# Order of the 32-slot and 64-slot matmuls within a pass of a mixture-of-experts kernel

### What does this kernel compute?

```python
D_MODEL, SEQ, N_EXPERTS, TOP_K, D_FF_EXPERT = 1024, 256, 8, 2, 3584

def swiglu(h, w_gate, w_up, w_down):
    return (jax.nn.silu(h @ w_gate) * (h @ w_up)) @ w_down

def moe_swiglu(h, w_router, w_gate, w_up, w_down):
    logits = jnp.einsum('bsd,de->bse', h, w_router).astype(jnp.float32)
    top_val, top_idx = lax.top_k(logits, TOP_K)
    gates = jax.nn.softmax(top_val, axis=-1)
    combine = jnp.sum(jax.nn.one_hot(top_idx, N_EXPERTS, dtype=jnp.float32) * gates[..., None],
                      axis=-2).astype(h.dtype)
    out = jnp.zeros_like(h)
    for e in range(N_EXPERTS):
        out = out + combine[..., e:e + 1] * swiglu(h, w_gate[e], w_up[e], w_down[e])
    return out
```

### What was edited?

In wide experts each gate and up pass runs the 32-slot matmuls of all eight row blocks, and then the 64-slot matmuls of all eight; each down pass does the same over all its 16 or 12 row blocks. The 64-slot experts keep their order. The transposes of the chunk before, which stood between the two groups of a gate pass, now stand between its 32-slot and its 64-slot part; in the up pass the wait for the SiLU, the gather and the second scatter stand there too, and the first scatter and the turning of the gates come after six row blocks of 64-slot matmuls, as before.

```diff
--- before.py
+++ after.py
@@ -1953,13 +1953,13 @@
                 wait_loaded(pe, x, q)
                 return ring[slot_of(x, q)]
 
-            def project(x, kind, c, ks):
+            def project(x, kind, c, ks, part):
 
                 xt = xT[x % 2 if isinstance(x, int) else 0]
                 main, extra = (G_MAIN, G_EXTRA) if kind == "gate" else (U_MAIN, U_EXTRA)
                 w, rows = CHUNKS[c] // 4, CHUNKS[c] // (2 * P)
-                if wide(x):
-                    for k in ks:
+                if part == "extra":
+                    for k in ks if wide(x) else ():
                         piece = weights_of(x, piece_no(x, kind, c, k))
                         for j in range(4):
                             sums, of_j = extra[j * EXTRA:(j + 1) * EXTRA, 0:w], piece[:, j * w:(j + 1) * w]
@@ -1970,7 +1970,7 @@
                             last = mm(sums, xt[:, k, MAIN:CAP], of_j, start=(k == 0), stop=(k == KD - 1))
                             if k == KD - 1:
                                 last.then_inc(extra_full, 1)
-                for k in ks:
+                for k in ks if part == "main" else ():
                     piece = weights_of(x, piece_no(x, kind, c, k))
                     for s in range(2):
                         for j in range(2):
@@ -1987,8 +1987,7 @@
                     if wide(x) and not (isinstance(x, int) and wide_before(x) == 0):
                         pe.wait_ge(y_extra_ready, wide_before(x))
                 blocks = 2 * DOWN[c]
-                for first in range(0, blocks, blocks // 2):
-                    ks = range(first, first + blocks // 2)
+                for ks in (range(blocks),):
                     if wide(x):
                         each = blocks // 4
                         for k in ks:
@@ -2052,21 +2051,25 @@
                             pe.wait_ge(xT_back, x + 2)
                         if not alone and x:
                             pe.wait_ge(added, (x - 1) * 4 + 2)
-                    project(x, "gate", c, FIRST_K)
+                    project(x, "gate", c, range(KD), "extra")
+                    if not wide(x):
+                        project(x, "gate", c, FIRST_K, "main")
                     if before is not None:
                         turn_acts(*before)
-                    project(x, "gate", c, SECOND_K)
+                    project(x, "gate", c, range(KD) if wide(x) else SECOND_K, "main")
                     if before is not None:
                         sum_down(*before)
                     elif not (isinstance(x, int) and x == 0):
                         pe.wait_ge(aT_turned_ready, n)
-                    project(x, "up", c, FIRST_K)
+                    project(x, "up", c, range(KD), "extra")
+                    if not wide(x):
+                        project(x, "up", c, FIRST_K, "main")
                     pe.wait_ge(main_silu, n + 1)
                     if c == 0 and not alone and x < EXPERTS - 1:
                         gather(x + 1)
                     if c and not alone and x:
                         scatter(x - 1, 1)
-                    project(x, "up", c, SECOND_K[0:2])
+                    project(x, "up", c, range(6) if wide(x) else SECOND_K[0:2], "main")
                     if c == 0 and not alone and x:
                         if x < EXPERTS - 1:
                             pe.wait_ge(xT_front, x + 2)
@@ -2074,7 +2077,7 @@
                         scatter(x - 1, 0)
                     if c:
                         turn_gates(x)
-                    project(x, "up", c, SECOND_K[2:])
+                    project(x, "up", c, SECOND_K[2:], "main")
                 if alone or x == LAST:
                     turn_acts(x, 1)
                     if not alone:
```

### Where does the old version spend its time?

How to read it: one execution, slowest core, us unless ns; L and a number is a source line. 1 busy time by engine, 2 the same in 40 slices (tenths; PEclk the granted TensorE clock), 3 DMA queues, 4 the chain that set the end, 5 groups by cost and what they waited for, 6 DMA issues and landing times. The chain is left out here.

```text
span 1260.4 us, 17477 instructions
## 1 busy us (share of the span) xinstructions
PE 1208.4 (96%) x7294; PEld 643.2 (51%) x7294; DVE 314.8 (25%) x526; ACT 257.5 (20%) x431; POOL 40.2 (3%) x74
## 2 busy tenths in 40 slices
PE   4999999998998999999999999999999989999996
PEld 3887888886887434343334334333434333433332
DVE  4586555546584200000101011001010010101102
ACT  4475334435462000000000000010000001000001
POOL 2200000000310000000000000000000000000000
PEclk9999999998998899999999999999999999999999
DMA  8527655514656789999999999999999999999994
GB/s 313 187 68 247 220 200 200 180 43 163 201 218 274 265 341 365 403 423 418 423 419 424 417 418 425 417 423 423 419 415 420 423 424 419 423 418 415 422 423 173
DMA packets 86413, 419.47 MB, mean 333 GB/s; under 512 B 6784, under 2 KB 29584, under 8 KB 63808
## 3 DMA queue, kind: packets, MB, share of 16 engines
q1 hardware_dynamic: 84224, 412.05, 81.6%
q0 software_dynamic: 2112, 6.33, 1.6%
HBM read 417.30 MB, written 1.05 MB: 332 GB/s over the span
## 5 line engine op out<-in xcount | busy, mean ns | idle before, releaser
L1977 PE MATMUL bank<-ring,xT 128*64 128x384 f32 (+1 forms) x2048 | 400.9, 543 | 0.1
L1977 PEld LDWEIGHTS bank<-ring,xT 128*64 128x64 f32 x2048 | 141.6, 137 | 248.6 <-issue 246.7
L2010 PE MATMUL bank<-ring,aT_main 128*64 128x512 f32 x896 | 197.4, 594 | 0.2 <-DMA ring<-in_w_down_e 0.2
L2010 PEld LDWEIGHTS bank<-ring,aT_main 128*64 128x64 f32 x896 | 62.8, 137 | 125.2 <-issue 124.1
L1970 PE MATMUL bank<-ring,xT 128*32 128x384 f32 (+1 forms) x1024 | 106.0, 547 | 4.5 <-DMA ring<-in_w_gate_e 3.2
L1496 DVE TENSOR_TENSOR facc<-facc,bank 128x512 f32<-128x512 f32 x28 | 19.2, 688 | 307.9 <-PE bank L1928 307.9
L1579 PE MATMUL bank<-hi,eT_hi 128*128 128x512 f32 x176 | 70.4, 400 | 1.7 <-DVE eT_lo L1333 1.7
L1583 PE MATMUL bank<-hi,eT_lo 128*128 128x512 f32 x176 | 68.8, 391 | 0.0
L1582 PE MATMUL bank<-lo,eT_hi 128*128 128x512 f32 x176 | 68.7, 390 | 0.0
L1970 PEld LDWEIGHTS bank<-ring,xT 128*32 128x32 f32 x1024 | 29.1, 109 | 68.8 <-issue 60.7
L1461 DVE COPY xT<-bank 128x384 f32<-128x384 f32 x8 | 4.5, 558 | 217.6 <-PE bank L1902 217.6
(11 more groups left out here) (239 smaller groups left out, 1260.6 us busy)
## 6 DMA issues: line engine op xcount, KB each, us to landing
ring<-in_w_down_e SPq DMA_DIRECT2D x40, 2048.0 KB, 24.5
ring<-in_w_gate_e SPq DMA_DIRECT2D x64, 1024.0 KB, 19.4
ring<-in_w_up_e SPq DMA_DIRECT2D x64, 1024.0 KB, 22.0
ring<-in_w_gate_e SPq DMA_DIRECT2D x64, 768.0 KB, 23.0
ring<-in_w_up_e SPq DMA_DIRECT2D x64, 768.0 KB, 19.1
ring<-in_w_down_e SPq DMA_DIRECT2D x32, 1024.0 KB, 20.3
raw<-in_w_gate_d SPq DMA_DIRECT2D x11, 1024.0 KB, 5.2
raw<-in_w_up_d SPq DMA_DIRECT2D x11, 1024.0 KB, 7.8
```

The source lines that it names most:

```text
L1977: last = mm(main[s][j * MAIN:(j + 1) * MAIN, 0:w], xt[:, k, 0:MAIN], piece[:, (2 * j + s) * w:(2 * j + s + 1) * w], start=(k == 0), stop=( ...
L2010: last = mm(D_MAIN[j * MAIN:(j + 1) * MAIN, :], aT_main[:, a:a + MAIN], piece[:, (k % 2) * D + j * BK:(k % 2) * D + (j + 1) * BK], start=( ...
```

### What were the times without the change?

| what | value |
|---|---|
| time, median of 3 runs | 1261.52 us (1261.16 to 1261.69) |
| profiled execution | 1262.33 us |
| its span | 1260.4 us |
| mean granted TensorE clock | 0.985 |
| PE busy (TensorE matmuls) | 1208.4 us, 96% |
| DVE (VectorE) / ACT (ScalarE) / POOL (GpSimd) busy | 314.8 / 257.5 / 40.2 us |
| read from HBM | 417.30 MB |
| rate from 529 us to 1217 us, slices of 21.5 us | 412 to 428 GB/s |
| PE waits for weights, expert stage | 3.2 us gate, 0.5 us up, 0.2 us down |

### Did it help?

The edit cost 0.58% of the run time.

| what | before | after |
|---|---|---|
| time, median of 8 runs each | 1262.61 us (1261.16 to 1264.99) | 1268.54 us (1266.57 to 1275.38) |
| ratio | | 1.0058, 95% interval 1.0040 to 1.0076 |
| profiled execution, its span | 1262.33, 1260.4 us | 1267.46, 1265.7 us |
| first 32-slot matmul to the end of the span | 839.7 us | 844.7 us |
| PE busy | 1208.4 us | 1201.7 us |

The kernel became slower by 0.58% by the ratio, about 7 us. The medians differ by 5.9 us, and the two traces account for 5.0 us, all in the expert stage. (The stage before it is untouched, and its length varies by a few microseconds from one profile to the next.

The account below looks back on a forecast made before the run. The prediction took the expert stage as limited by weight transfers and TensorE almost in balance. Delayed work +7, switches -2 and slack -1.5 gave +3.5 to +4 us, a lower clock perhaps 1 to 2 more: 1265 us, range 1257 to 1271 us.

Parts of the forecast that it names:

- the direction: Whole kernel: slower, at chance 0.53, against faster 0.25 and within 0.2% 0.22.
- almost in balance: Expert stage: a row block arrives every 2.5 us; TensorE needs 1.79 us in a 64-slot expert, 2.73 us in a 96-slot one.
- The size of the delay: Last 96-slot expert: four blocks' 64-slot work, 7.1 us, no longer fills the wait and is left for afterwards; +7 us.
- The forecast's eighth landing: Start of the last 96-slot expert: at 1025 us the eighth row block lands 17.5 us later.
- Held slots: First expert: slots held 3.8 us longer, about cancelling its own saving in when transfers become continuous.
- only one place was named: TensorE runs out of blocks at the start of the last 96-slot expert, idle 3.2 us before the change.
- Savings of the switches: Wide experts: one return trip between the shapes removed in each of 24 passes, some 0.3 us a pass, 7 us in all.
- the forecast had 2: Behind the empty ring at 1020 us: about 2 us of the switch savings count at the end.
- 1.5 us of slack: Behind the last 96-slot expert's wait: hardly any TensorE slack, 1.2 us idle in 1230 to 1240 us; -1.5 in the sum.
- a lower clock: In the longer wait for blocks: a lower clock could add 1 to 2 us.
- 7 - 2 - 1.5: End of the kernel: +7 delayed work, -2 switches, -1.5 slack, giving +3.5 to +4 us.

### Why the direction was right and which of its terms were not

Times "by the common start" are counted in each trace from the first 32-slot matmul, where the expert stage begins. The visits are those of the eight experts; the first, third, fifth and seventh have 96 slots.

**What sets the end.** The forecast said that TensorE and the transfers are almost in balance: 64-slot experts use blocks faster than they arrive and 96-slot experts only partly refill the ring. That held. Transfers run at a DMA share of 1.01 and 420 GB/s from 540 to 1225 us in both kernels, while TensorE's busy time in that stretch fell from 680.9 to 670.5 us. The Trainium skill, "DMA: Bandwidth & Descriptors", section "Where 436 GB/s comes from", gives about 435 GB/s as the ceiling of the SBUF ports and 425 GB/s for one transfer of 16 MB; the trace's 420 GB/s lies just below both. The same section says that for transfers between HBM and SBUF a limit of about 358 GB/s on the HBM side binds; here it did not, and the measurement decides.

**Main cause.** The change put the 32-slot matmuls of all eight row blocks ahead of the first 64-slot matmul. Where few blocks are in the ring, the last of the eight lands late, and the 7.0 us of 64-slot work on the first four blocks, which used to fill the wait, is left for after it. Shown by three measurements; the expert stage is read from one profiled execution of each kernel. Changing only the first gate and the first up pass of the last 96-slot expert, two passes of 24, made the kernel 0.45% slower (0.28 to 0.62%) and its expert stage 4.1 us longer. Putting these two back in the changed kernel brought it from 0.58% (0.40 to 0.76%) to 0.23% (0.07 to 0.39%) above the kernel before, and the stage from +5.0 to +0.9 us. With half-size weight loads, so that no block was ever late, the changed order was 8.2 us faster than the old one. In the trace the 64-slot work of the seventh visit's gate pass begins at 1044.00 us, behind the eighth landing, where before it began at 1031.46 us, behind the fourth.

**The size of the delay: the number right, in part by luck.** The forecast had 7 us at the seventh visit, for the 64-slot work of four blocks left until all eight had landed; by the common start the second chunk of this visit is 7.0 us later. But the first gate and up pass changed by themselves delay it by 4.9 us: 4.1 us by the start of the down pass, and 0.8 us in the up pass. A part of the delayed work is made up for, which the forecast left out: the 32-slot matmuls of three of the last four blocks (3 x 0.89 = 2.7 us) used to follow that work and now run in the wait. An estimate from these rows, 7.0 - 2.7 = 4.3 us, is near the 4.1 us. The other 2.1 us come with the change to the other visits, 1.5 us of them with the first visit's alone: in the changed kernel the eighth gate block was taken 2.3 us later by the common start than with the two passes changed alone. So a term taken too large and one taken for nothing met at 7. The forecast's eighth landing, 17.5 us after 1025 us, was late too: two blocks were there at 1023.45 us, the third at 1025.96, and the changed kernel took the eighth at 1040.80.

**Held slots cancel against savings: wrong.** The forecast let the longer hold of slots in the first expert cancel against that expert's own savings. With only the first visit changed, its passes were shorter, but the transfers moved less, the second chunk of the seventh visit began 1.5 us later and the expert stage came out 1.4 us longer. That the transfers fall behind is shown by the bytes: 0.9 MB less by 530 us in the changed kernel, 2.1 us at 420 GB/s. How much of it reaches the end is not settled: the medians there give a ratio of 1.0008 (0.9997 to 1.0018). The shift fits what is left in the stage when late passes are put back, +0.9 us with the seventh visit's and +1.3 us with those of the third, fifth and seventh: TensorE there waits 1.2 us in the eighth visit for a down piece, where it waited 0.2 us before. That it is the whole of the rest was not shown.

**Where blocks are short: only one place was named.** The forecast had TensorE short of blocks only at the seventh visit. The trace after has waits in the first chunks of the third, the fifth and the seventh, 14.5 us in place of 3.9 us. The third and the fifth had none before. In the fifth TensorE now takes five gate blocks without a wait and the last three as they land: enough stock for a group of four and not for eight. By the common start the distance from the kernel before grew by 4.6 us in the third visit and 7.2 us in the fifth. It did not spoil the sum, because TensorE, had it come earlier, would have waited at the seventh visit: with the first gate and up passes of all three visits put back it waited there 5.9 us, and the kernel, 0.16% above the one before, was not clearly faster than with the seventh visit's alone put back, 0.23%.

**Savings of the switches: the price right, the count too low.** The forecast took 0.3 us for each return trip between the shapes, one in each of 24 passes, 7 us in all. The price is 0.27 us in a gate pass. But an up pass ran in three groups before, of four, two and two row blocks, as the first expert's shows in the trace before:

```profile
441.85 3.64 PE L1970 MATMUL bank<-ring,xT 128*32 128x512 f32 x32
...
456.15 1.92 PE L1970 MATMUL bank<-ring,xT 128*32 128x512 f32 x16
...
461.59 1.93 PE L1970 MATMUL bank<-ring,xT 128*32 128x512 f32 x16
```

So an up pass loses two return trips, and the stage 32, not 24. Where blocks are never late, the up passes of the first expert became 0.58 and 0.43 us shorter, its gate and down passes 0.27 to 0.30 us, and the stage 8.2 us. The Trainium skill, "TensorEngine Tiling (Array Packing)", section "Key Properties", says that a change of tiling mode drains the engine; the trace agrees in so far as a gate pass with two changes fewer is 0.27 us shorter with the same matmuls. From the second chunk of the seventh visit to the eighth visit's first down pass 1.3 us of the savings count, where the forecast had 2.

**Slack and clock.** The forecast had 1.5 us of slack at the end, and 1 to 2 us of possible extra for a lower clock. It read the slack from the 1.2 us of idle time in 1230 to 1240 us. That idle time is no slack: it is a wait for VectorE's activations, behind TensorE's own last matmuls, and it is as long after the change. Before:

```profile
1215.29 3.65 PE L2010 MATMUL bank<-ring,aT_main 128*64 128x512 f32 x16 [0.24 <-DMA ring<-in_w_down_e]
1233.44 1.07 PE L2026 MATMUL bank<-ident,acts_main 128*128 128x128 f32 x6 [1.25 <-DVE acts_main L1474]
```

and after:

```profile
1238.66 1.07 PE L2025 MATMUL bank<-ident,acts_main 128*128 128x128 f32 x6 [1.25 <-DVE acts_main L1474]
```

The slack lay earlier in the eighth visit, where the kernel before was held up by landings of a down piece and of up blocks. From the first down pass to the scatter behind it the changed kernel takes 0.8 us less. The clock falls in both kernels at the hole of the seventh visit, to 0.87 in one stretch of 10 us before and 0.83 after, so there it adds nothing that was not there. The forecast's 7 - 2 - 1.5 gives 3.5 us; measured, 7.0 - 1.3 - 0.8 gives 4.9 us, against 5.0 us in the traces. So the sum came out low by its two deductions.

**What stays open.** The medians differ by 5.9 us and the ratio gives 7 us (5 to 10), more than the 5.0 us of the traces. Three of the eight executions of the changed kernel took 1272 to 1275 us at a mean clock of 0.977 to 0.979, where its others had 0.984 to 0.988. The traces are of other executions, so what these three lost time on isn't known. The trace with the seventh visit's two passes put back is of the fastest execution of ten, and by the medians that kernel is 3.1 us above the one before, not 0.9; so the share of the loss that those two passes do not carry is known only roughly.

### What carries over to other kernels?

- When loads and compute are in balance, longer groups of one kind of work need as many blocks in stock as the group is long. Look at the fewest blocks that the ring holds at the start of each pass, not at its depth: in the fifth visit a group of four passed where eight waited. Once the transfers were only some 2 us behind, groups of four waited there too.
- A saving on an engine that later waits for data is worth only what lies behind its last wait. Here 8.2 us of saving were to be had and 1.3 us counted, while of the 7.0 us of delay in front of that 5.0 us reached the end. Use long groups where stock is ample, and short ones where it isn't.
- A buffer that is released by the second of two uses is held longer by every reordering that parts the two.

### What was not expected of the hardware?

Going from the 32-slot to the 64-slot shape and back costs little: 0.27 us for a return trip in a gate pass (two groups 21.16 us, one group 20.89 us). And the granted clock follows a hole with a delay: in the changed kernel it is still 1.00 in 1035 to 1040 us, where TensorE was busy for 2.42 of 5 us, is 0.66 in the next 5 us, where it was busy for 4.20, and is back at 1.00 from 1045 us. Of the two levels, 2.4 and 1.2 GHz, 1.00 is the upper one all the time, and 0.66 a mean over both. The matmuls behind the hole pay for it: the eighth gate block took 1.93 us, where the two before it took 1.06 us each.
